# Hybrid attention and state-space encoder block on 8 cores: decay blocks masked by triangles first, B and C product multiplied in last from PSUM, with new orders on all engines

## The chip, the cores and the metric

One Trainium2 chip, 8 NeuronCores, one program on each. Cores 0 to 3 share one die, cores 4 to 7 the other. The metric is the device time in microseconds (us) of the slowest core; a run is one execution of the whole kernel, and the time given is the median of the runs. Engines are TensorE (PE), VectorE (DVE), ScalarE (ACT), GpSimd (POOL) and SyncE (SP), which only issues transfers here. They run five independent instruction streams that meet at semaphores.

## What is computed

One encoder layer over two sequences of 512 tokens, width 1024, all in float32. The part that the change touches is the intra-chunk part of the state-space branch:

```python
acum = jnp.cumsum(jnp.moveaxis(dt * a, 2, -1), axis=-1)
lower = jnp.tril(jnp.ones((CHUNK, CHUNK), dtype=bool))
seg = acum[..., :, None] - acum[..., None, :]
decay = jnp.exp(jnp.where(lower, seg, -jnp.inf))
cb = jnp.einsum('bclgn,bcsgn->bcgls', cm, bm)
y_diag = jnp.einsum('bcgrls,bcsgrp->bclgrp', cb[:, :, :, None] * decay, xdt)
...
y = y_fwd + y_bwd + d_skip.astype(jnp.float32).reshape(gr)[..., None] * xs
```

`xdt` is x times the step size dt. Around it stand: RMSNorm and one input projection; windowed attention; the state-space scans in both directions; a gated merge; cross-attention to 256 memory tokens; a SwiGLU feed-forward block of hidden width 2816; residual adds and a last norm.

## The kernel before

**Tiling.** Cores 0 to 3 take one sequence, 4 to 7 the other; each core owns one chunk of 128 tokens and recomputes what it needs of the other three ("slots" LEFT, OWN, RIGHT, FAR). There is no exchange between cores.

**Weights.** All weights stream from HBM as 100 units of 128x2048 floats (1 MB). SP issues them into a ring of five slots (`ring` tiles), later also into `late`, `tokens` and `work` tiles; a transfer waits until TensorE has used the unit that held its slot. ScalarE rounds each unit to fp32r (`w_hi`, L342, three buffers), VectorE computes the remainder (L348, called the low part here), and TensorE multiplies in three fp32r products, hi x hi, hi x lo and lo x hi (L366, L369, L370). TensorE waits for a unit's low part before it uses the unit.

**State-space branch.** It runs in four groups p = 0 to 3 of 8 heads, and the groups overlap with the projections. `project(g, i)` makes channel tile i of group g (units x, x, bc); two PSUM banks alternate, so that tile i+2 needs ScalarE's `read_tile(g, i)` (two copies, L1230). `pad` (POOL, L1853) fills the edges, `convolve` (DVE, four instructions of L2065) runs the taps, `silu` (ACT, L1302) follows, `conv_turn` (PE, L724) transposes and `read_turned` (ACT) copies out. Each `read_tile(g, i)` from i = 2 on waits for `convolve(g, i-2)`.

**Decay blocks, group p.** The running sums go to DRAM and come back spread over all partitions by two 512 KB transfers, `load_sums` (L425); `shift` (POOL, L1862) subtracts, `log_decay` (DVE, 8 instructions of L2083) takes the minimum, `decay` (ACT, Exp, L1230) exponentiates. Beside it: `correlate` (PE, L687) puts the product of B and C, 128x128, into PSUM bank 5; `mask` (DVE, two instructions of L2074) multiplies it by the upper and the lower triangle into `work_106`; `weigh_own` (POOL, two instructions of L1882, 128x1024) multiplies by dt; `both_ways` (DVE, L2088) adds the two; `decayed` (DVE, L2093) multiplies by the exponential; `diagonal` (PE, L700) uses the block. Then `finish_y` (L2118), `gate_y` (L2125, L2129), `turn_y` (PE, L614), `high_y` (ACT), `rest_y` (DVE, L1963) and `branch` (the units wb) follow.

**Order.** Every engine's order is written out by hand, as a list of calls at the end of its function; an engine that waits holds up all that stands behind in its list. The order has no other source.

**Start.** Tokens (four transfers of 512 KB), the first half of the first unit (L388), its second half (first L409) and the constants load first; `first_high(1)` (ACT, L324) and `first_low_rest` (POOL, L333) split the second half, which `project_early(1, 0)` needs.

Of the kernel before, what the change touches and what calls it, by code (L numbers as in the profile page):

```python
# [303 lines left out]
padded conv_step conv_done turned tm_ready own_ready xw_ready st_done st_ready cb_done cb_ready off_done off_read  # L304
# [77 lines left out]
def sync_program(sp, m, sem, landed, x_landed, dram):  # L382
# [35 lines left out]
    def load_sums(g):  # L418

        sp.wait_ge(sem["sums_stored"], 16)  # L420
        if g:
            sp.wait_ge(sem["m_ready"], g)
# [61 lines left out]
    load_taps()  # L484
    unit("x", 0, 1)
    unit("q", 0, 1)
    unit("q", 0, 0)
    unit("q", 1, 1)
    unit("q", 1, 0)
    unit("bc", 0)  # L490
    unit("z", 0, 0)
    load_reach()
    unit("x", 1, 0)
    unit("z", 0, 1)
    unit("x", 1, 1)
    unit("bc", 1)
    store_sums()
    load_sums(0)
    unit("z", 1, 0)
    unit("x", 2, 0)  # L500
    unit("z", 1, 1)
    load_sums(1)
    unit("wb", 0, 0)
    unit("wb", 0, 1)
    load_branch_gain()
    unit("bc", 2)
    unit("x", 2, 1)
    unit("z", 2, 0)
    unit("x", 3, 0)
    unit("z", 2, 1)  # L510
    unit("wb", 1, 0)
    load_sums(2)
    unit("wb", 1, 1)
    unit("x", 3, 1)
    unit("bc", 3)
    unit("z", 3, 0)
    unit("z", 3, 1)
    unit("k")
    unit("wb", 2, 0)
    unit("wb", 2, 1)  # L520
    load_sums(3)
    unit("v")
    unit("gate", 0, 0)
    unit("gate", 0, 1)
    unit("gate", 1, 1)
    unit("gate", 1, 0)
    unit("gate", 2, 0)
    unit("gate", 2, 1)
    unit("gate", 3, 0)
    unit("gate", 3, 1)  # L530
    load_memory_gain()
# [3 lines left out]
    unit("mk", 0)  # L535
    unit("mk", 2)
    unit("mk", 1)
    unit("wa", 0)
    unit("wa", 1)
    unit("mk", 3)  # L540
    load_gain("g_cross", 0)
    unit("wa", 3)
    unit("wa", 2)
    unit("mv", 0)
    unit("wo", 1)
    unit("wo", 0)
    load_resid()
    unit("wo", 2)
    unit("wo", 3)
    unit("wq", 0)  # L550
    unit("mv", 1)
    unit("wq", 1)
    unit("wq", 2)
    unit("wq", 3)
    unit("mv", 3)
    unit("wc", 0)
    unit("mv", 2)
    unit("wc", 2)
    unit("wc", 1)
    unit("gu", 0, 0)  # L560
    load_gain("g_ffn", 2)
    unit("gu", 0, 1)
    unit("wc", 3)
    unit("gu", 3, 1)
    unit("down", 1)
    unit("gu", 1, 1)
    unit("gu", 1, 0)
    unit("gu", 2, 1)
    unit("gu", 2, 0)
    unit("down", 2)  # L570
    unit("down", 0)
    unit("gu", 4, 1)
    unit("gu", 3, 0)
    unit("gu", 5, 1)
    unit("gu", 4, 0)
    unit("gu", 6, 1)
    unit("gu", 5, 0)
    unit("gu", 6, 0)
    unit("down", 3)
    unit("down", 6)  # L580
    unit("gu", 7, 1)
    unit("down", 4)
# [18 lines left out]
def tensor_program(pe, m, sem, w):  # L601
# [431 lines left out]
    conv_turn(1, 2)
    diagonal(0)
# [26 lines left out]
    project(3, 0)  # L1061
    project(3, 1)
    states(2, 0)
    branch(1, 0)
    branch(1, 1)
    states(2, 1)
    states(2, 2)
    project(3, 2)
    correlate(2)
    offsets(2, 0)  # L1070
    offsets(2, 1)
    conv_turn(3, 0)
# [13 lines left out]
    states(3, 0)  # L1086
    branch(2, 0)
    correlate(3)
    states(3, 1)
# [6 lines left out]
    offsets(3, 0)  # L1096
    offsets(3, 1)
# [22 lines left out]
    memory_keys(1, 1)  # L1120
    turn_probs(0, 0)
    turn_probs(0, 1)
    scores(1, 2)
    turn_probs(0, 2)
    scores(1, 4)
    memory_keys(2, 0)
    turn_probs(0, 3)
    memory_keys(2, 1)
    turn_probs(0, 4)
    scores(1, 6)  # L1130
# [59 lines left out]
    gate_up(3, 1)  # L1190
    turn_hidden(2)
    down(1)
# [9 lines left out]
    gate_up(6, 1)  # L1202
    turn_hidden(5)
    down(4)
    gate_up(7, 0)
    gate_up(7, 1)
    down(5)
    turn_hidden(6)
    gate_up(8, 0)
    gate_up(8, 1)  # L1210
    turn_hidden(7)
    down(6)
    gate_up(9, 0)
    turn_hidden(8)
    gate_up(9, 1)
    down(7)
    gate_up(10, 0)
    turn_hidden(9)
    gate_up(10, 1)
# [6 lines left out]
def scalar_program(act, m, sem, w, x_landed):  # L1226
# [123 lines left out]
    def unit(*name):  # L1350
        w.high(act, U[name])
# [192 lines left out]
    unit("q", 0, 0)  # L1544
    unit("q", 0, 1)
    silu(0, 0)
    copy_step_rows()
    rates()
    read_turned(0, 0)
    read_tile(0, 2)  # L1550
    magnitudes()
    unit("q", 1, 0)
    read_tile(0, 3)
    unit("q", 1, 1)
    unit("bc", 0)
    read_query(0)
    silu(0, 1)
    read_query(1)
    unit("z", 0, 0)
    silu(0, 2)  # L1560
    read_tile(0, 4)
    unit("z", 0, 1)
    read_turned(0, 1)
    read_turned_query(0)
    read_tile(0, 5)
    silu(0, 3)
    unit("x", 1, 0)
    read_turned(0, 2)
    unit("x", 1, 1)
    read_turned(0, 3)  # L1570
    silu(0, 4)
    sum_decays()
    read_turned_query(1)
    unit("bc", 1)
    read_z(0)
    keep_own(0)
    read_turned(0, 4)
    read_tile(1, 0)
    read_states(0, 0)
    silu(0, 5)  # L1580
    read_states(0, 1)
    read_tile(1, 1)
    decay(0)
    read_tile(1, 2)
    unit("z", 1, 0)
    silu(1, 0)
    read_tile(1, 3)
    unit("z", 1, 1)
    silu(1, 1)
# [1241 lines left out]
```

## Time and profile before

| | |
|---|---|
| median of 3 runs | 543.77 us (543.75 to 544.15) |
| the profiled execution, its own time | 540.93 us |
| its span, slowest core (core 1) | 539.1 us; all cores 536.3 to 539.1 us |
| TensorE, VectorE, ScalarE, GpSimd busy | 93%, 79%, 65%, 17% of the span |
| moved by DMA | 117.47 MB, mean 218 GB/s |
| granted TensorE clock, mean of core 1 | 0.988 |

The profile is one execution, shown for core 1. Between its span and its time lie 1.83 us outside of the first and last instruction. The median lies 2.84 us above the profiled execution, so a difference in us is worked out in the profile and then applied to the median. 0.2% of the time is 1.09 us.

### The profile page before, as it was taken

What the parts mean: (1) busy time and instruction counts of PE and PEld (TensorE: products, weight loads), DVE (VectorE), ACT (ScalarE), POOL (GpSimd) and SP (SyncE); (2) the same over time, 40 slices, a digit from 0 to 9 for tenths busy, and PEclk for the clock granted to TensorE, in tenths of its full rate; (3) what the DMA queues carried; (4) which work ended last, traced back from release to release, by engine and by line L of the source; (5) the groups of instructions that cost most, each with busy time, mean ns of one, the idle gap of its engine ahead of it and who ended that gap; (6) DMA issues with size and microseconds to landing.
All of it is one profiled execution on the core that took longest, in us unless ns stands there. A gap on an engine that the chain in (4) does not pass through costs nothing.

```text
span 539.1 us, 6908 instructions; the slowest of 8 cores (536.3 to 539.1 us)
## 1 busy us (share of the span) xinstructions
PE 503.3 (93%) x2673; PEld 420.6 (78%) x2673; DVE 426.9 (79%) x459; ACT 349.0 (65%) x415; POOL 92.2 (17%) x122
## 2 busy tenths in 40 slices
PE   2899999978999799999999899999999989999995
PEld 2888786667778677888977689978889868888784
DVE  1787886899979968999987977367865588988995
ACT  3885684466845538456677767645667688777773
POOL 0112031743453431535100000000000000000000
PEclk9999999989999889999999999999999999999999
DMA  8952934549242746275699961188989899799961
GB/s 202 319 179 102 297 117 117 198 138 308 100 157 78 131 181 235 78 172 219 224 291 324 332 240 74 56 259 268 319 268 278 264 346 334 260 290 342 340 237 40
DMA packets 18672, 117.47 MB, mean 218 GB/s; under 512 B 2192, under 2 KB 2640, under 8 KB 5968
## 3 DMA queue, kind: packets, MB, share of 16 engines
q1 hardware_dynamic: 18640, 117.03, 67.1%
q8 instruction: 21, 0.34, 0.3%
q14 instruction: 11, 0.09, 0.1%
HBM read 116.47 MB, written 0.56 MB: 217 GB/s over the span
## 4 chain that ended last, share of the span: by engine, by line
PE 69%; DVE 12%; DMA 10%; ACT 4%; issue 3%; POOL 1%; SPq 0%; DVEq 0%; ACTq 0%
PE ps L366 20%; PE ps L370 19%; PE ps L369 19%; DVE work L2065 4%; DMA late<-w_all_dram 3%; DVE ring L348 2%; DMA work<-x_all_dram 2%; PE ps L854 2%; DMA late<-mem_dram 2%; DMA work<-sums_dram 2%; ACT w_hi L342 1%; PE ps L680 1%; DMA ring<-w_all_dram 1%; PE ps L839 1%; PE ps L694 1%
## 5 line engine op out<-in xcount | busy, mean ns | idle before, releaser
L348 DVE TENSOR_TENSOR ring<-ring,w_hi 128x2048 fp32r<-128x2048 f32 x69 | 158.2, 2299 | 21.9 <-ACT w_hi L342 21.5
L342 ACT ACTIVATE w_hi<-ring 128x2048 fp32r<-128x2048 f32 x69 | 132.2, 1920 | 42.4 <-PE ps L370 33.0
L366 PE MATMUL ps<-tokens,w_hi 128*128 128x512 f32 (+2 forms) x288 | 104.8, 364 | 5.9 <-DVE ring L348 3.4
L369 PE MATMUL ps<-tokens,w_hi 128*128 128x512 f32 (+2 forms) x288 | 100.3, 348 | 0.0
L370 PE MATMUL ps<-tokens,ring 128*128 128x512 f32 (+2 forms) x272 | 96.0, 353 | 0.0
L1230 ACT ACTIVATE work<-ps 128x512 f32<-128x512 f32 (+3 forms) x88 | 47.3, 553 | 66.9 <-PE ps L370 25.2
L2065 DVE SCALAR_TENSOR_TENSOR work<-work,taps,work 128x512 f32<-128x512 f32 (+1 forms) x96 | 79.0, 824 | 5.5 <-POOL work L1853 2.8
L366 PEld LDWEIGHTS ps<-tokens,w_hi 128*128 128x128 f32 x288 | 56.3, 195 | 15.3 <-issue 8.9
L366 PE MATMUL ps<-w_hi,work 128*128 128x512 f32 x164 | 65.7, 400 | 1.8 <-DVE work L1963 1.8
L370 PE MATMUL ps<-w_hi,work 128*128 128x512 f32 x164 | 64.5, 393 | 0.0
L369 PEld LDWEIGHTS ps<-tokens,w_hi 128*128 128x128 f32 x288 | 56.3, 196 | 7.5 <-issue 1.2
L1853 POOL TENSOR_TENSOR work<-work,con 128x6 f32<-128x6 f32 (+1 forms) x88 | 41.2, 497 | 109.3 <-ACT work L1230 109.3
L370 PEld LDWEIGHTS ps<-tokens,ring 128*128 128x128 f32 x272 | 53.1, 195 | 6.7
L366 PE MATMUL ps<-w_hi,tokens 128*128 128x256 f32 (+1 forms) x168 | 57.9, 344 | 0.0
L370 PE MATMUL ps<-w_hi,tokens 128*128 128x256 f32 (+1 forms) x168 | 56.3, 335 | 0.0
L369 PE MATMUL ps<-ring,tokens 128*128 128x512 f32 (+1 forms) x136 | 47.0, 346 | 0.0
L366 PEld LDWEIGHTS ps<-w_hi,work 128*128 128x128 f32 x164 | 30.8, 188 | 9.1 <-DVE work L1963 2.3
L370 PEld LDWEIGHTS ps<-w_hi,work 128*128 128x128 f32 x164 | 30.8, 188 | 7.0
L348 DVE TENSOR_TENSOR late<-late,w_hi 128x2048 fp32r<-128x2048 f32 x14 | 32.0, 2288 | 4.6 <-ACT w_hi L342 4.6
L370 PEld LDWEIGHTS ps<-w_hi,tokens 128*128 128x128 f32 x168 | 31.6, 188 | 3.6
L366 PEld LDWEIGHTS ps<-w_hi,tokens 128*128 128x128 f32 x168 | 31.7, 189 | 3.4 <-issue 0.5
L342 ACT ACTIVATE w_hi<-late 128x2048 fp32r<-128x2048 f32 x14 | 27.0, 1926 | 9.3 <-PE ps L370 7.5
(208 smaller groups left out, 842.3 us busy)
## 6 DMA issues: line engine op xcount, KB each, us to landing
ring<-w_all_dram SPq DMA_DIRECT2D x69, 1024.0 KB, 8.1
late<-w_all_dram SPq DMA_DIRECT2D x14, 1024.0 KB, 11.4
tokens<-w_all_dram SPq DMA_DIRECT2D x11, 1024.0 KB, 14.4
work<-sums_dram SPq DMA_DIRECT2D x8, 512.0 KB, 7.9
work<-w_all_dram SPq DMA_DIRECT2D x4, 1024.0 KB, 15.0
work<-x_all_dram SPq DMA_DIRECT2D x4, 512.0 KB, 8.8
ring<-w_all_dram SPq DMA_DIRECT2D x2, 512.0 KB, 9.9
late<-g_ssm_dram SPq DMA_DIRECT2D x1, 1024.0 KB, 9.4
```

The costliest lines, as they stand in the source:

```text
L342: act.activation(m.w_hi[:, u % NR_HI], m.raw[SLOT[u]], ACT.Copy).then_inc(sem["w_hi_ready"], 1)
L348: dve.tensor_tensor(m.w_lo[SLOT[u]], m.raw[SLOT[u]], m.w_hi[:, u % NR_HI].bitcast(F32), ALU.subtract).then_inc(sem["w_lo_dve"], 1)
L366: mm = pe.matmul(out, l_hi, r_hi, start=start, stop=False)
L369: pe.matmul(out, l_hi, r_lo, start=False, stop=False)
L370: return pe.matmul(out, l_lo, r_hi, start=False, stop=stop)
L680: mm = pe.matmul(ps[:, 6 if a else 5], m.b_tm[:, OTHERS[a]], m.xs[:, OTHERS[a]], start=a < 2, stop=a != 1)
L694: pe.matmul(ps[:, 7 - a], m.conv_c, m.states[:, a], start=True, stop=True).then_inc(sem["off_done"], 1)
L839: mm = pe.transpose(ps[:, 6 + n % 2, i * P:(i + 1) * P], m.s_att[:, it, h, kb * P:(kb + 1) * P], ident)
L854: mm = pe.matmul(ps[:, 1, i * HD:(i + 1) * HD], m.pt[:, (3 * i + kb) // 4, c * P:(c + 1) * P], m.v_att[:, kb, g * HD:(g + 1) * HD], start= ...
L1230: act.activation(out, src, func, scale=scale).then_inc(sem[signal], 1)
L1853: pool.tensor_tensor(dst, src, mask, ALU.mult).then_inc(sem["padded"], 1)
L2065: dve.scalar_tensor_tensor(dst, src, m.taps[:, c:c + 1], dst, ALU.mult, ALU.add).then_inc(sem["conv_step"], 1)
```

## The change

In group p, `mask` goes. `weigh_own` takes the triangles from the constants instead of the masked product, so it no longer waits for TensorE. `both_ways` and `decayed` are as before, and a new step `times_cb` multiplies by the product of B and C, read from PSUM with one 128x1024 instruction:

```diff
-        pool.wait_ge(sem["cb_ready"], 2 * p + 2)
-        if p:
+        if p == 0:
+            pool.wait_ge(sem["con_landed"], 16)
+            pool.wait_ge(sem["dta_ready"], 1)
+        else:
             pool.wait_ge(sem["t_sum"], p)
             pool.wait_ge(sem["y_done"], p)
         for way, dst in ((1, m.tl), (0, m.tu)):
-            one = m.cb[:, way].unsqueeze(1).to_broadcast([P, GH, P])
+            tri = (CON_UP, CON_LOW)[way]
+            one = m.con[:, tri:tri + P].unsqueeze(1).to_broadcast([P, GH, P])
...
-    def mask(p):
-
-        dve.wait_ge(sem["cb_done"], p + 1)
-        if p:
-            dve.wait_ge(sem["masked"], 2 * p)
-        for way, tri in enumerate((CON_UP, CON_LOW)):
-            dve.tensor_tensor(m.cb[:, way], ps[:, 5, 0:P], m.con[:, tri:tri + P], ALU.mult).then_inc(sem["cb_ready"], 1)
-
...
     def decayed(p):
         dve.wait_ge(sem["e_ready"], p + 1)
         dve.wait_ge(sem["t_sum"], p + 1)
-        dve.tensor_tensor(m.tu, m.tu, m.fb[:, 0], ALU.mult).then_inc(sem["m_ready"], 1)
+        dve.tensor_tensor(m.tu, m.tu, m.fb[:, 0], ALU.mult).then_inc(sem["k_ready"], 1)
+
+    def times_cb(p):
+        dve.wait_ge(sem["cb_done"], p + 1)
+        dve.wait_ge(sem["k_ready"], p + 1)
+        cb = ps[:, 5, 0:P].unsqueeze(1).to_broadcast([P, GH, P])
+        dve.tensor_tensor(m.tu, m.tu, cb, ALU.mult).then_inc(sem["m_ready"], 1)
```

`load_sums(p+1)` now waits for `decayed(p)` by its new signal `k_ready`. The lists of calls of all five engines are rewritten. SP at the start and around group 1:

```diff
+    load_identity()
     tokens(0)
-    load_identity()
     tokens(1)
     first_half()
     tokens(2)
+    load_step_weights()
     load_token_gain()
     tokens(3)
+    load_constants()
+    load_taps()
     unit("x", 0, 0)
-    load_constants()
-    load_rows()
-    load_step_weights()
-    load_taps()
     unit("x", 0, 1)
...
     unit("z", 1, 1)
+    unit("wb", 0, 1)
     load_sums(1)
     unit("wb", 0, 0)
-    unit("wb", 0, 1)
```

ScalarE around group 0's exponential. `work_107` is the decay block, `work_100` the padded input of the convolution, `work_97` the convolved tiles, `work_102` and `work_105` turned tiles and states. Before:

```order
73 L1230 ACTIVATE work_107<-work_107 128x1024
74 L1230 ACTIVATE work_100<-ps 128x4x128
75 L1230 ACTIVATE work_97<-ps,taps 128x512
76 L342 ACTIVATE w_hi<-ring_51 128x2048
77 L1302 ACT_TABLE_LOAD
78 L1302 ACTIVATE work_97<-work_97,taps 128x512
```

After:

```order
71 L1302 ACTIVATE work_97<-work_97,taps 128x512
72 L1230 ACT_TABLE_LOAD
73 L1230 ACTIVATE work_107<-work_107 128x1024
74 L1230 ACTIVATE work_100<-ps 128x4x128
75 L1230 ACTIVATE work_97<-ps,taps 128x512
76 L1230 ACTIVATE work_102<-ps 128x4x128
```

`silu(1, 0)` moved ahead of `decay(0)` and `read_tile(1, 2)`, and a unit's high part (L342) moved away from between them.

VectorE from `log_decay(0)` to `gate_y(0)`. `work_109` and `work_108` are the two weighed blocks, `work_110` the offsets, `work_98` tile 4. Before:

```order
73 L2083 SCALAR_TENSOR_TENSOR work_107<-work_107,sums 128x128 x8
74 L2074 TENSOR_TENSOR work_106<-ps,con 128x128 x2
75 L2065 SCALAR_TENSOR_TENSOR work_97<-work_100,taps,work_97 128x512 x4
...
85 L2065 SCALAR_TENSOR_TENSOR work_97<-work_100,taps,work_97 128x512 x4
86 L2065 SCALAR_TENSOR_TENSOR work_98<-work_100,taps,work_98 128x512 x4
87 L348 TENSOR_TENSOR ring_58<-ring_53,w_hi 128x2048
88 L2118 TENSOR_TENSOR y<-y,ps 128x512
89 L2125 TENSOR_TENSOR y<-y,zs 128x512
90 L2129 TENSOR_TENSOR work_110<-y,late_59 128x512
91 L348 TENSOR_TENSOR ring_54<-ring_49,w_hi 128x2048
```

After:

```order
81 L2083 TENSOR_TENSOR work_109<-work_109,work_108 128x1024
82 L2088 TENSOR_TENSOR work_109<-work_109,work_107 128x1024
83 L2094 TENSOR_TENSOR work_109<-work_109,ps 128x1024
...
86 L2068 SCALAR_TENSOR_TENSOR work_97<-work_100,taps,work_97 128x512 x4
87 L348 TENSOR_TENSOR ring_57<-ring_52,w_hi 128x2048
88 L348 TENSOR_TENSOR ring_58<-ring_53,w_hi 128x2048
89 L2119 TENSOR_TENSOR y<-y,ps 128x512
90 L2126 TENSOR_TENSOR y<-y,zs 128x512
91 L2130 TENSOR_TENSOR work_110<-y,late_59 128x512
92 L2068 SCALAR_TENSOR_TENSOR work_98<-work_100,taps,work_98 128x512 x4
```

The masks are gone, the multiplication from PSUM (L2094) is new, and tile 4's convolution moved from ahead of `gate_y(0)` to behind it. On TensorE `turn_y(0)` moved from behind `project(2, 0)` to ahead of `conv_turn(1, 3)`, `diagonal(0)` from behind the units z of group 1 to ahead of them.

GpSimd, from `shift(0)` on. Before:

```order
31 L1862 TENSOR_TENSOR work_107<-work_107,sums 128x1024
...
36 L1871 TENSOR_TENSOR y<-work_103,rows 128x512
...
41 L1882 TENSOR_TENSOR work_108<-work_106,dt 128x1024
42 L1882 TENSOR_TENSOR work_109<-work_106,dt 128x1024
```

After:

```order
31 L1862 TENSOR_TENSOR work_107<-work_107,sums 128x1024
...
40 L1885 TENSOR_TENSOR work_108<-con,dt 128x1024
41 L1885 TENSOR_TENSOR work_109<-con,dt 128x1024
...
46 L1871 TENSOR_TENSOR y<-work_103,rows 128x512
```

`skip(0)` (L1871) moved from ahead of the weighing to behind it. Two `pad` calls stand ahead of the weighing in both.

## Rows read from the trace of the kernel before

**Rows 1.** Page, part 1: busy us (share of the span) and instructions of each engine.

```profile
PE 503.3 (93%) x2673; PEld 420.6 (78%) x2673; DVE 426.9 (79%) x459; ACT 349.0 (65%) x415; POOL 92.2 (17%) x122
```

**Rows 2.** Waits of TensorE: engine, line <- releaser: us in total, times, longest us.

```profile
PE ps L785 <- DVE work L1974: 9.6, 2, 7.8
PE ps L366 <- DVE ring L348: 3.4, 3, 1.7
PE ps L614 <- DVE work L2129: 1.6, 1, 1.6
```

**Rows 3.** Windows of 20 us: busy by engine, then PE clock, DMA share, GB/s.

```profile
100.00:120.00 20.00, 15.89 (x73) 12.73 (x72) 19.47 (x20) 10.33 (x13) 9.69 (x11) 0.91 0.32 103
120.00:140.00 20.00, 18.26 (x102) 15.40 (x102) 19.61 (x28) 12.22 (x16) 6.30 (x10) 1.00 0.74 250
180.00:200.00 20.00, 17.22 (x67) 13.53 (x66) 17.26 (x24) 6.44 (x11) 7.58 (x7) 0.83 0.77 196
```

**Rows 4.** Windows of 2 us, same columns, on the clock after two stalls.

```profile
188.00:190.00 2.00, 2.00 (x7) 1.54 (x6) 0.67 (x1) 0.00 (x0) 2.00 (x1) 0.50 1.01 307
300.00:302.00 2.00, 0.35 (x4) 0.11 (x1) 2.00 (x3) 1.66 (x4) 0.00 (x0) 1.00 1.05 360
```

**Rows 5.** Timeline of group 0's decay block: start us, us, engine, line, count [idle before].

```profile
94.09 1.90 POOL L1862 TENSOR_TENSOR work<-work,sums 128x1024 f32<-128x1024 f32 x1 [10.89 <-DMA work<-sums_dram]
98.92 0.47 DVE L2074 TENSOR_TENSOR work<-ps,con 128x128 f32<-128x128 f32 x2
99.32 6.13 DVE L2065 SCALAR_TENSOR_TENSOR work<-work,taps,work 128x512 f32<-128x512 f32 x4
99.47 4.64 POOL L1882 TENSOR_TENSOR work<-work,dt 128x1024 f32<-128x1024 f32 x2 [0.42 <-DVE work L2074]
107.47 3.11 DVE L2065 SCALAR_TENSOR_TENSOR work<-work,taps,work 128x512 f32<-128x512 f32 x4
110.50 1.22 DVE L2088 TENSOR_TENSOR work<-work,work 128x1024 f32<-128x1024 f32 x1
```

**Rows 6.** The same timeline, ScalarE and TensorE, up to the 4.11 us stall.

```profile
99.03 1.06 ACT L1230 ACTIVATE work<-work 128x1024 f32<-128x1024 f32 x1 [1.52 <-DVE work L2083]
106.61 1.91 ACT L342 ACTIVATE w_hi<-ring 128x2048 fp32r<-128x2048 f32 x1
108.54 1.28 ACT L1302 ACT_TABLE_LOAD   x1
109.83 0.72 ACT L1302 ACTIVATE work<-work,taps 128x512 f32<-128x512 f32 x1
110.61 1.11 PE L724 MATMUL ps<-con,work 128*128 128x128 f32 x4 [4.11 <-ACT work L1302]
```

**Rows 7.** Timeline around `project(2, 0)`.

```profile
125.71 3.20 DVE L2065 SCALAR_TENSOR_TENSOR work<-work,taps,work 128x512 f32<-128x512 f32 x2
131.04 0.68 DVE L2118 TENSOR_TENSOR y<-y,ps 128x512 f32<-128x512 f32 x1
131.27 0.47 PE L366 MATMUL ps<-tokens,w_hi 128*128 128x512 f32 x1 [1.74 <-DVE ring L348]
133.09 2.28 DVE L348 TENSOR_TENSOR ring<-ring,w_hi 128x2048 fp32r<-128x2048 f32 x1
```

**Rows 8.** Timeline from the masks of group 1 to `project(3, 0)`.

```profile
151.91 0.49 DVE L2074 TENSOR_TENSOR work<-ps,con 128x128 f32<-128x128 f32 x2 [2.57 <-PE ps L687]
186.02 0.77 PE L366 MATMUL ps<-tokens,w_hi 128*128 128x512 f32 x1 [1.20 <-DVE ring L348]
```

**Rows 9.** The start: the first unit's second half issued, its landing, split; a window.

```profile
7.15 0.97 SPq L409 DMA_DIRECT2D ring<-w_all_dram  x1
DMA to landing us min/median/max: 9.5/9.5/9.5
18.81 1.11 ACT L324 ACTIVATE w_hi<-ring 128x1024 fp32r<-128x1024 f32 x1
16.00:18.00 2.00, 2.00 (x10) 2.00 (x11) 1.97 (x8) 2.00 (x6) 0.00 (x0) 1.00 0.81 150
```

More of the change, by code:

```diff
@@ L522, in sync_program @@
     unit("v")
+    unit("gate", 0, 1)
     unit("gate", 0, 0)
-    unit("gate", 0, 1)
+    unit("gate", 1, 0)
     unit("gate", 1, 1)
-    unit("gate", 1, 0)
     unit("gate", 2, 0)
@@ L1544, in scalar_program @@
     unit("q", 0, 0)
+    silu(0, 0)
     unit("q", 0, 1)
-    silu(0, 0)
     copy_step_rows()
+    read_tile(0, 2)
     rates()
-    read_turned(0, 0)
-    read_tile(0, 2)
     magnitudes()
+    silu(0, 1)
     unit("q", 1, 0)
@@ L1912, in gpsimd_program @@
     pad(1, 2)
+    skip(0)
     pad(1, 3)
     pad(1, 4)
+    shift(1)
     pad(1, 5)
-    shift(1)
-    pad(2, 0)
     weigh_others(1, 0)
@@ L2401, in vector_program @@
     unit("x", 1, 0)
+    convolve(0, 5)
     running_sums()
@@ L2404, in vector_program @@
     rest_query(0)
+    unit("x", 1, 1)
     rest_query(1)
-    unit("x", 1, 1)
     unit("bc", 1)
-    convolve(0, 5)
     log_decay(0)
-    mask(0)
+    read_offset(0, 0)
     convolve(1, 0)
-    read_offset(0, 0)
     read_offset(0, 1)
     convolve(1, 1)
+    unit("z", 1, 0)
     both_ways(0)
     decayed(0)
-    unit("z", 1, 0)
+    times_cb(0)
     convolve(1, 2)
     join_offsets(0)
+    convolve(1, 3)
     unit("z", 1, 1)
-    convolve(1, 3)
-    convolve(1, 4)
     unit("x", 2, 0)
@@ L2425, in vector_program @@
     gate_y(0)
+    convolve(1, 4)
+    log_decay(1)
     unit("wb", 0, 0)
-    log_decay(1)
+    rest_y(0)
     convolve(1, 5)
-    rest_y(0)
     unit("wb", 0, 1)
@@ L2432, in vector_program @@
     unit("x", 2, 1)
-    mask(1)
-    unit("bc", 2)
     read_offset(1, 0)
     read_offset(1, 1)
+    both_ways(1)
+    unit("bc", 2)
     convolve(2, 1)
     unit("z", 2, 0)
-    both_ways(1)
+    decayed(1)
     convolve(2, 2)
     convolve(2, 3)
-    unit("z", 2, 1)
-    decayed(1)
+    times_cb(1)
     convolve(2, 4)
     join_offsets(1)
+    unit("z", 2, 1)
     finish_y(1)
@@ L2448, in vector_program @@
     unit("x", 3, 0)
+    unit("wb", 1, 0)
+    unit("wb", 1, 1)
     rest_y(1)
-    unit("wb", 1, 0)
+    convolve(2, 5)
     log_decay(2)
-    convolve(2, 5)
-    unit("wb", 1, 1)
     convolve(3, 0)
     unit("x", 3, 1)
+    unit("bc", 3)
     convolve(3, 1)
-    unit("bc", 3)
     unit("z", 3, 0)
-    mask(2)
     read_offset(2, 0)
@@ L2463, in vector_program @@
     both_ways(2)
+    decayed(2)
     join_offsets(2)
-    decayed(2)
+    times_cb(2)
     convolve(3, 3)
@@ L2483, in vector_program @@
     unit("gate", 0, 1)
+    unit("gate", 1, 0)
     decayed(3)
-    unit("gate", 1, 0)
     unit("gate", 1, 1)
+    times_cb(3)
     read_offset(3, 0)
@@ L2558, in vector_program @@
     scale_resid(1, 0)
+    unit("wq", 0)
     add_mixer(1)
```

389 lines of the change are left out of this document (194 added, 195 removed).

## The prediction, made before the changed kernel was run

> **What bounds the kernel now.** I read the shares first: TensorE is busy for 503.3 of 539.1 us [rows 1], so only some 36 us can be won or lost without changing its own work, which the change leaves alone but for the order. Then I read TensorE's waits [rows 2]. Its first products wait for the tokens (9.6 us), which no order can spare much of. What lies in reach of this change is in the state-space groups: 4.1 us once for `silu(1, 0)` [rows 6], 3.4 us in three waits for low parts of units, 1.6 us once for `gate_y(1)`. Third, the windows [rows 3]: from 100 to 140 us VectorE is busy 39.1 of 40 us, and there TensorE is not. So between 96 and about 186 us VectorE's queue sets the pace, and elsewhere TensorE does. Fourth, the clock: TensorE is granted 0.91 from 100 to 120 us and 0.83 from 180 to 200 us [rows 3]; in the worst 2 us it is 0.50, its lower level of 1.2 GHz [rows 4]. A mean of 0.83 over 20 us is 6.8 us at half speed, or 3.4 us lost. Of these I count 2.9 us as work (the rest falls into waiting). The cost of a stall therefore may be twice that of the wait itself.
>
> **Step 1, instructions.** Per group the change removes two masks, 0.47 us together [rows 5], and adds one 128x1024 instruction with a PSUM operand. The trace has no such instruction. The same shape from SBUF takes 1.22 us [rows 5], a half-width one from PSUM 0.68 us [rows 7], so 1.15 to 1.36 us bound it, and I take 1.2. Net +0.7 us of VectorE per group, +2.9 us in all. In groups 0 to 2 it lies in the bound queue; in group 3 I cost it at nothing, covered by the gate projections on TensorE; without this cover it is 0.7 us. The new semaphore and the third pass cost no other engine anything. A gain from the algebra alone exists only where `weigh_own` was waiting for the masks: 0.42 us in group 0 [rows 5].
>
> **Step 2, group 0 up to the stall.** The sums come back at 94.1 us as before, and `log_decay(0)` ends at 98.9 [rows 5]. `weigh_own(0)` now starts at about 98.0 instead of 99.5, since `skip(0)` (1.15 us) and the wait are behind it. Before, its two instructions ran for 4.64 us beside `convolve(1, 0)`, which took 6.13 us where the next one takes 3.11 [rows 5]: 3.0 us of hold-up. The hold-up remains, half of it now on `log_decay(0)`. VectorE: 98.9 + 1.5 + 0.65 (`read_offset(0, 0)`) + 3.1 + 1.5 = 105.6 us, against 105.45 before. The rule behind it is in the Trainium skill, "SBUF — State Buffer", in its points on the shared pair of ports: a VectorE instruction with two SBUF inputs and a GpSimd instruction that reads SBUF exclude each other, for the whole instruction of whoever came first. By that rule the new PSUM multiplication, with one SBUF input, is not held up and holds nothing up, nor did the masks, so the hold-up moves and does not grow; were it held up like a convolution, each group would cost up to 2 us more.
>
> Then ScalarE. Before: `read_tile(1, 2)`, a high part of 1.91 us, a table load of 1.28 us, and `silu` of 0.72 us stood between, so that TensorE waited from 106.5 to 110.61 [rows 6]. Now `silu(1, 0)` follows at once, 106.3 us, and TensorE turns the tile at 106.5. But the exponential and its table are now in front of `read_tile(1, 2)`, which `project(1, 4)` needs: 106.3 + 1.3 + 1.05 + 1.15 = 109.8 us. Before, the table load for Exp ran in idle time and Exp itself at 99.03 [rows 6]. So the 4.1 us wait becomes one of about 2.9 us one step later, and `project(1, 4)` starts at 109.8 instead of 111.05: **1.2 us ahead**. The Trainium skill ("ScalarE: Activation LUTs", What ACT_TABLE_LOAD costs) speaks against this order: a switch of tables costs a load of 1.28 us and a drain of 1.38 us, 2.66 together. By that, `project(1, 4)` would start at 111.2 and nothing would be won here. The trace shows the load of 1.28 us and the activation 1.29 us after its start, with no drain between [rows 6], so I stay with 109.8.
>
> **Step 3, to `project(2, 0)`.** VectorE from 105.6 us: offset and add 1.4, convolution 3.1, low part 2.2, `both_ways` 1.15, `decayed` 1.15, `times_cb` 1.2, convolution 3.1, join 0.7, convolution 3.1, two low parts 4.4, `finish_y` and `gate_y` 2.1. That is 23.6 us, so y is gated at 129.2, against 133.1 before (the low part behind it starts at 133.09 [rows 7]). The difference is the convolution of tile 4, moved behind, which cost 3.1 + 1.6 us of hold-up by `shift(1)` (two instructions of it took 3.20 [rows 7]), less 0.75 of step 1. TensorE now needs y at this place: it is through with the units z at about 127.7 and waits 1.5 us. It starts `project(2, 0)` at about 130.2 instead of 131.27 [rows 7], with `turn_y(0)` already done, 0.45 us more. **1.6 us ahead.** What is late here is y, not a unit.
>
> **Step 4, to `project(3, 0)`.** VectorE before needed from 133.1 us to 185.9 (end of the low part of x(3, 0), for which TensorE waited [rows 8]), 52.8 us, of which it was idle for 3.7: 2.57 as the head of its queue, the mask, waited for TensorE's correlation [rows 8], and three times 0.3 to 0.5. Now the stretch has tile 4's convolution more (3.1), 1.2 - 0.5 for the new multiplication, and the hold-up by `shift(1)`, 1.6; 54.5 us of work. The mask's wait is gone. A new one comes, about 1.2 us: the low part of z(2, 0) asks for a high part that stands in ScalarE's list behind `read_tile(2, 2)`, which TensorE releases at about 158. 129.2 + 54.5 + 1.2 = 184.9 us against 186.02: **1.1 us ahead**. `load_sums(1)` is now behind wb(0, 1) on SP, which waits for `project(1, 5)`, 118.2 us; with 1 MB ahead and up to 10 us to land it comes back by about 128 to 132, and `log_decay(1)` asks at 132.3 + 1.6; I cost it at nothing, covered by that convolution; the late end of it costs 1.5 us.
>
> **Step 5, the clock.** The slow stretch after 183 us followed TensorE waits of 1.58 and 1.20 us [rows 2, 8] with transposes between. By my walk three waits remain there, on the low part of z(2, 1), on `gate_y(1)` and on x(3, 0), together some 3 us but more spread. After the same length of waiting at 300 us the clock stayed at 1.00 [rows 4]. So either may happen. I take the kept clock as slightly likelier: **2.9 us**.
>
> **Step 6, the start.** The second half of the first unit was issued at 7.15 and landed 9.5 us later, at 16.65 [rows 9], and ScalarE took it up at 18.8 [rows 9]. Now 780 KB (step weights, constants, taps) stand ahead of it. At 330 GB/s, between the rates of two busy windows [rows 4], that is 2.4 us, landing at 19.1, and **0.4 us lost**; at the 150 GB/s of the window from 16 us [rows 9] it is 5.2 us, landing at 21.9, and 3.0 us lost. The identity ahead of the tokens costs nothing; the third transfer binds the first products, and what is ahead of it is the same.
>
> Behind 190 us I find only permutations whose steps TensorE covers, and in the feed-forward block a list of transfers with fewer blocked issues; from -0.5 to +0.5 us, taken as 0.
>
> **Sum.** -1.1 - 2.9 + 0.4 = -3.6 us: the profiled 540.93 would be 537.3, and the median 543.77 would be **540.2 us**.
>
> **Rivals.** (B) The clock falls again after the waits at 177 to 185 us. Everything else as above: -0.7, **543.1 us**. For it: three waits stand there. Against it: they are shorter and further apart. (C) VectorE's queue gains more: hold-ups miss each other and neither y nor a high part is late, so that group 2 starts with the 1.6 us ahead and the waits of 3 us there go as well: **538.2 us**. Against it: 39.1 of 40 us busy. (D) Slower: the second half of the first unit lands late. Every us that it lands after 18.8 us delays all of TensorE's later work, up to 3.0 us; with the clock as in B that is -1.1 + 3.0, **545.7 us**; it decides from a landing at about 20 us. For it: the bytes in front are certain. Against: only the slowest stretch of the start is so slow. (E) The change does nothing that counts, since the weighing still stands behind `shift(0)` on GpSimd, which waits for the transfer, so that it cannot use the idle 10.9 us [rows 5]; the multiplication's 0.7 us on three groups eats the reordering: **544.0 us**.
>
> **How the numbers follow.** Forecast 0.43, B 0.22, C 0.12, D 0.12, E 0.11. 0.2% (1.09 us) is about what a measurement can tell from no change. Faster by more: forecast, C, and a third of B, 0.62. Within: the rest of B and most of E, 0.23. Slower: D and a part of E, 0.15. The range reaches from C, less 0.4, to below D's full price: 537.8 to 544.9.
>
> **What would show it.** Right: no TensorE wait on L1302 near 106 us but one on a copy of ScalarE at about 107 to 110; a wait on the gating at about 128; clock 1.00 from 180 to 200 us; the PSUM multiplication at 1.2 us. Wrong: a wait at 22 us on GpSimd's split of the first unit; a clock below 0.9 after 185; VectorE idle by more than 2 us before z(2, 0); a TensorE wait of over 1 us behind 200 us that was not there.

## The result, and the profile after

The changed kernel takes 546.6 us beside 543.8 us before, the medians of all 20 runs of each. The ratio is 1.0057 with an interval of 1.0045 to 1.0069, so about 3.1 us **slower**, where 3.6 us faster was forecast. The time also lies above the range. The ratio and the numbers below leave out runs and cores in which a whole die showed a lower clock.

What ends last is the slowest of eight cores, and the first view to open is the list of cores, here of the changed kernel's profiled execution (547.66 us):

```profile
core 0: 545.9 us, clock 0.984
core 1: 537.0 us, clock 0.990
core 2: 538.2 us, clock 0.984
core 3: 541.9 us, clock 0.988
core 4: 529.4 us, clock 0.994
core 5: 538.3 us, clock 0.990
core 6: 540.6 us, clock 0.984
core 7: 544.4 us, clock 0.984
```

In the profiled executions the cores ended within 2.8 us of each other before and within 16.5 us now, and the fastest is 6.9 us ahead of the fastest of before. So there are two losses: the cores' mean, and the scatter around it. The 2.8 us of the profiled execution are unusually little: over all runs the cores of the kernel before end 6 to 8 us apart in the mean, those of the changed one 13. Below, the scatter is given by one number, the slowest core less the mean of the eight: 3.0 to 4.1 us for the kernel before on three chips, 5.6 and 6.0 us for the changed one in its two sets of runs.

TensorE's waits in the changed kernel, core 0 (columns as in [rows 2]):

```profile
PE ps L785 <- DVE work L1977: 10.1, 1, 10.1
PE ps L366 <- DVE ring L348: 5.8, 5, 3.5
PE ps L366 <- DVE tokens L1982: 3.3, 1, 3.3
PE ps L724 <- ACT work L1230: 3.2, 2, 1.7
PE ps L724 <- ACT work L1302: 1.7, 2, 1.5
```

The waits at the start are longer: 9.6 us in two waits before, 10.1 us in one now [rows 2]. The waits for low parts of units are five in place of three, with one of 3.5 us in place of 1.7. The windows of 20 us, changed kernel, core 0 (columns as in [rows 3], PE clock third from the end) show where:

```profile
100.00:120.00 20.00, 19.19 (x105) 15.95 (x104) 19.40 (x19) 9.60 (x12) 10.00 (x11) 1.00 0.22 61
180.00:200.00 20.00, 18.24 (x79) 13.19 (x77) 14.88 (x17) 8.37 (x13) 8.48 (x9) 1.00 0.81 211
200.00:220.00 20.00, 16.46 (x64) 12.22 (x63) 17.99 (x17) 11.08 (x13) 7.59 (x13) 0.91 0.29 106
```

The two windows in which TensorE was short before, 100 to 120 and 180 to 200 us, are better: busy 19.19 us for 15.89, clock 1.00 for 0.83 [rows 3]. The new hole is from 200 to 220 us. Before, the same window was full (kernel before, core 1):

```profile
200.00:220.00 20.00, 20.00 (x83) 14.69 (x82) 15.23 (x14) 14.63 (x16) 8.11 (x12) 1.00 0.43 158
```

To see where eight cores gain or lose, I counted TensorE's 2673 matmuls and took the start of the nth in each core. Means over the cores in us, one profiled execution each:

| kernel | 300th | 600th | 900th | 1050th | last |
|---|---|---|---|---|---|
| before | 66.1 | 133.4 | 201.2 | 231.7 | 531.6 |
| changed | 67.2 | 131.8 | 200.1 | 233.1 | 532.9 |
| changed, again | 67.5 | 132.5 | 200.7 | 234.5 | 535.3 |

The changed kernel is 1.1 us behind at 66 us, 1.6 us ahead at 132, still 1.1 us ahead at 200, and then needs 33.0 us where 30.5 sufficed. (The two lists differ in their order, so the nth matmul is not everywhere the same piece of work.)

That stretch, changed kernel, core 0 (timeline as in [rows 5]):

```profile
166.16 12.44 SPq L409 DMA_DIRECT2D ring<-w_all_dram  x3
178.70 2.36 SPq L425 DMA_DIRECT2D work<-sums_dram  x2
195.37 1.90 POOL L1862 TENSOR_TENSOR work<-work,sums 128x1024 f32<-128x1024 f32 x1 [9.47 <-DMA work<-sums_dram]
197.30 3.74 DVE L2078 SCALAR_TENSOR_TENSOR work<-work,sums 128x128 f32<-128x128 f32 x8 [2.56 <-POOL work L1862]
200.97 6.28 DVE L2068 SCALAR_TENSOR_TENSOR work<-work,taps,work 128x512 f32<-128x512 f32 x4
201.72 4.20 POOL L1885 TENSOR_TENSOR work<-con,dt 128x1024 f32<-128x1024 f32 x2
207.17 4.49 DVE L348 TENSOR_TENSOR ring<-ring,w_hi 128x2048 fp32r<-128x2048 f32 x2
209.60 0.47 PE L366 MATMUL ps<-tokens,w_hi 128*128 128x512 f32 x1 [3.54 <-DVE ring L348]
```

Read it from the bottom. TensorE stands for 3.54 us before `project(3, 2)`, because the low part of unit x(3,1) starts only at 207.17. Ahead of it on VectorE is `convolve(3, 0)`, which takes 6.28 us and not 3.11, as `weigh_own(2)` (L1885) runs on GpSimd at the same time. Ahead of that is `log_decay(2)`, 3.74 us and not 2.19, beside `weigh_others`, after a wait for `shift(2)`. And `shift(2)` waits 9.47 us for the sums of group 2. Seven of eight cores wait for this low part, for 1.8 to 3.5 us; core 4 does not, and it is the fast one. In the list of SyncE, `load_sums(2)` has moved from ahead of the units wb(1,1) and x(3,1) to behind them. Of the three units in the first line, wb(1,0), x(3,1) and wb(1,1), the last two find no free slot until about 178 us, so the sums are issued at 178.70, although `decayed(1)`, for which they wait by their own signal, ended at 167.6 us. The second lands 16.2 us after its issue, at 195.3. Before, on the same core, `decayed(1)` ended at 174.1, the sums were issued at 174.22, and the second landed 7.9 us after its issue.

### The profile page after: what moved, and what is told of

Same layout as the page of the kernel before. It is cut to its first block, busy times and chain, and to the rows that moved or that the text cites. A ratio compares the mean times of both kernels' runs of the same rounds, so it can differ in the third digit from the quotient of the medians.

```text
span 545.9 us, 6906 instructions; the slowest of 8 cores (529.4 to 545.9 us)
## 1 busy us (share of the span) xinstructions
PE 506.4 (93%) x2673; PEld 422.6 (77%) x2673; DVE 431.0 (79%) x455; ACT 347.4 (64%) x415; POOL 87.7 (16%) x122
## 4 chain that ended last, share of the span: by engine, by line
PE 64%; DVE 16%; DMA 13%; ACT 3%; issue 2%; SPq 1%; POOL 1%; DVEq 0%
PE ps L366 19%; PE ps L370 18%; PE ps L369 18%; DVE work L2068 6%; DMA work<-sums_dram 4%; DMA ring<-w_all_dram 4%; DVE ring L348 3%; DMA work<-g_mix_dram 2%; DMA late<-mem_dram 2%; PE ps L854 2%; DVE work L2078 2%; PE ps L839 1%; PE ps L694 1%; PE ps L614 1%; ACT w_hi L342 1%
## 5 line engine op out<-in xcount | busy, mean ns | idle before, releaser
L342 ACT ACTIVATE w_hi<-ring 128x2048 fp32r<-128x2048 f32 x69 | 132.3, 1919 | 45.0 <-PE ps L370 25.3
L2068 DVE SCALAR_TENSOR_TENSOR work<-work,taps,work 128x512 f32<-128x512 f32 (+1 forms) x96 | 80.7, 841 | 4.7 <-POOL work L1853 2.1
L1853 POOL TENSOR_TENSOR work<-work,con 128x6 f32<-128x6 f32 (+1 forms) x88 | 39.3, 477 | 103.6 <-ACT work L1230 103.6
L342 ACT ACTIVATE w_hi<-late 128x2048 fp32r<-128x2048 f32 x14 | 26.9, 1924 | 5.4 <-PE ps L370 5.4
```

The source lines that it names most:

```text
L342: act.activation(m.w_hi[:, u % NR_HI], m.raw[SLOT[u]], ACT.Copy).then_inc(sem["w_hi_ready"], 1)
L1853: pool.tensor_tensor(dst, src, mask, ALU.mult).then_inc(sem["padded"], 1)
L2068: dve.scalar_tensor_tensor(dst, src, m.taps[:, c:c + 1], dst, ALU.mult, ALU.add).then_inc(sem["conv_step"], 1)
```

## The experiments

**Theory.** The late sums of group 2 make the stall; a second, smaller loss is the start; the algebra costs what its instruction costs. **Rivals:** the multiplication and the hold-ups on VectorE as such (A); the start, which scatters the cores (S). The theory is called T below.

All runs in one table, each against the kernel before on the same chip. "Cores' mean" is the difference of the mean span of the cores, "over mean" the slowest core less the mean (before: 3.0 to 4.1).

| run | ratio, interval | cores' mean, us | over mean, us |
|---|---|---|---|
| changed, again | 1.0078 (1.0051 to 1.0106) | +1.3 | 6.0 |
| sums2_early | 0.9944 (0.9912 to 0.9976) | -2.7 | 3.7 |
| start_back | two runs, 547.5 and 548.1 beside 545.5 | -0.5 | 5.6 |
| both | 0.9888 (0.9853 to 0.9923) | -4.4 | 2.2 |
| both, again | two runs, 540.4 and 541.5 beside 546.2 | -4.5 | 3.8 |
| algebra_only | 1.0051 (1.0021 to 1.0082) | +2.6 | 3.8 |
| before_sums2_late | 0.9994 (0.9977 to 1.0010) | -0.9 | 3.7 |
| before_start | 1.0020 (0.9997 to 1.0044) | +1.4 | 2.9 |
| weigh2_late | 0.9992 (0.9954 to 1.0030) | -1.2 | 5.2 |
| x31_first | 1.0022 (0.9984 to 1.0060) | -0.9 | 6.4 |
| masks012 | 0.9975 (0.9960 to 0.9991) | -1.4 | 3.3 |
| masks01 | 0.9869 (0.9822 to 0.9916) | -6.0 | 3.5 |

The means are good to 0.5 to 1.4 us. They use every core that counts; for start_back the cores of its two runs alone would give +0.4 and not -0.5.

> The changed kernel itself once more, as the measure for the runs beside it. Every theory: ratio to the kernel before 1.0045 to 1.0069 as first measured, the wait of 2.0 to 3.7 us for the low part of x(3,1) at about 205 us on six to eight cores, and cores that end 10 to 16 us apart.

It did as before, at a ratio of 1.0078: the stall is there on seven cores, 2.0 to 3.5 us, and the cores end 13.7 us apart in the profiled execution.

**1. The sums of group 2 early again.**

```diff
     unit("wb", 1, 0)
+    load_sums(2)
     unit("x", 3, 1)
     unit("wb", 1, 1)
-    load_sums(2)
```

> The changed kernel with one line moved: on SyncE the two transfers of load_sums(2) go ahead of the units x(3,1) and wb(1,1) again. Theory T (the loss comes mostly from these late sums: shift(2) then weighs into the convolutions and TensorE waits 2.0 to 3.7 us for the low part of x(3,1) at about 205 us on seven of eight cores): that wait is gone or under 1 us, the second sums land by about 188 us instead of 195.4, and the time falls by 2.5 to 4 us against the changed kernel, to a ratio of 0.998 to 1.001 against the kernel before. Rival A (the added multiplication and the hold-ups of the new order on VectorE): the wait stays above 2 us and the ratio stays at 1.005 to 1.006. Rival S (the start and the scatter of the cores): the wait goes, but the slowest core still ends at 543 us or later, ratio 1.003 to 1.005.

The stall is gone on all eight cores and the ratio is 0.9944: faster than the kernel before, and better than any theory said. The cores' mean gains 4.0 us on the changed kernel's (+1.3 to -2.7), and the scatter falls as well. Rivals A and S fall as the main cause. The same place, core 0:

```profile
166.32 0.80 SPq L425 DMA_DIRECT2D work<-sums_dram  x2
184.53 3.95 POOL L1862 TENSOR_TENSOR work<-work,sums 128x1024 f32<-128x1024 f32 x1
193.42 2.19 DVE L2078 SCALAR_TENSOR_TENSOR work<-work,sums 128x128 f32<-128x128 f32 x8
195.53 3.11 DVE L2068 SCALAR_TENSOR_TENSOR work<-work,taps,work 128x512 f32<-128x512 f32 x4
198.81 5.80 POOL L1885 TENSOR_TENSOR work<-con,dt 128x1024 f32<-128x1024 f32 x2
200.23 2.62 DVE L348 TENSOR_TENSOR ring<-ring,w_hi 128x2048 fp32r<-128x2048 f32 x1 [1.60 <-ACT w_hi L342]
```

The sums are issued at 166.32 us, 12.4 us earlier than in the changed kernel and 7.9 us earlier than in the kernel before, and have landed by 177.2 (188 was expected). So the edit does more than undo a delay: with the new orders the place ahead of x(3,1) is much earlier than it was. `shift(2)` no longer waits, so GpSimd and VectorE pass this place at other times: the convolution is over when the weighing begins, and now GpSimd is the one held up, 5.80 us, for which TensorE does not wait. From the 900th to the 1050th matmul the cores need 29.8 us where the changed kernel needs 33.0. Of these 3.2 us, 2.2 are the stall in the mean of eight cores and about 0.9 are work at half clock behind it, 3.4 us on each of four cores.

**2. The old start.** SyncE's list up to z(0,1) as before: the token gain ahead of the step weights, and constants, rows, step weights and taps behind x(0,0).

> The changed kernel with the order of SyncE's transfers of the kernel before up to z(0,1): token gain ahead of the step weights, constants, rows, step weights and taps behind x(0,0). Theory T: TensorE's first product is back at 15.8 us (17.1 on core 0 of the changed kernel), the waits of 1.0 to 1.7 us at 21 us for GpSimd's split are gone, all cores are 1.0 to 1.5 us earlier at 35 us, and 1 to 1.5 us of that are left at the end, ratio 1.003 to 1.004. Rival A: ratio 1.005 to 1.006, since what is won at the start is lost to VectorE's queue by 130 us, where the changed kernel was ahead anyway. Rival S: the start makes the scatter, so the spread between fastest and slowest core falls from 15 to below 6 us and the ratio to 1.000 or less.

The first half of the expectation came, a little smaller: 66.4 us at the 300th matmul for 67.2, and 130.9 at the 600th for 131.8; the wait for GpSimd's split, 0.4 to 1.7 us on six cores of the changed kernel, is left on two with 0.45 us. The stall at 203 us remains, 1.9 to 3.5 us on all eight cores. Only two runs count, so the end says little; that the cores end 11 and 13 us apart, where S wanted less than 6, speaks against S.

**3. Both.**

> Both edits together: load_sums(2) ahead of x(3,1), and the start of the kernel before. Theory T: the two are independent and add, 3.5 to 5.5 us less than the changed kernel, ratio 0.995 to 1.000. Rival A: above 1.003. Rival S: the spread of the cores is below 6 us and the ratio below 0.997.

4.4 and, on another chip, 4.5 us ahead of before in the cores' mean; 1.7 us of it is the start (-2.7 to -4.4). The ratio of 0.9888 is below the 0.995 to 1.000 of T, whose size was thus too small. It is also what S had said here: a ratio below 0.997 and, in these two runs, cores that end 5.5 us apart in the mean. On the other chip they end 9 us apart, and S has against it that the old start alone left the scatter at 5.6 us.

> The changed kernel with load_sums(2) early and the old start once more, on the chip of the runs beside it: ratio 0.985 to 0.993 as first measured.

**4. The algebra alone,** in the orders of before (mask out, triangles into the weighing, the multiplication directly behind `decayed`).

> The kernel before with the new algebra alone: the masks go, the weighing takes the triangles, and the multiplication by the product of B and C from PSUM stands right behind decayed in each group; every other order is as before. Theory T: 1.2 minus 0.5 us more of VectorE per group, on the path in groups 0 to 2, so 0 to 2 us slower, ratio 1.000 to 1.004, with the 4.1 us wait at 106 us still there. Rival A (the algebra itself is the loss): ratio 1.005 or more. A third answer, below 0.998, would say that the mask's own waits (2.57 us in group 1) were worth more than the multiplication.

Ratio 1.0051, cores' mean +2.6 us: by its number this goes to A (1.005 or more), with an interval that reaches into the range of T. The trace shows the price of one multiplication (core 2, VectorE; the lines are `decayed`, `times_cb` and the next low part):

```profile
107.69 1.23 DVE L2088 TENSOR_TENSOR work<-work,work 128x1024 f32<-128x1024 f32 x1
109.02 1.22 DVE L2094 TENSOR_TENSOR work<-work,ps 128x1024 f32<-128x1024 f32 x1
110.16 2.28 DVE L348 TENSOR_TENSOR ring<-ring,w_hi 128x2048 fp32r<-128x2048 f32 x1
```

The multiplication needs what `decayed` makes, and starts 109.02 - 107.69 = 1.33 us after it; the low part, which needs neither, follows 1.14 us later. Without the multiplication (kernel before, core 2) the low part follows `decayed` after 1.14 us, so the multiplication adds 1.33 us to the queue, against 0.4 to 0.5 for the masks: 0.9 us in each of three groups in which VectorE sets the pace, 2.7 us by this sum. That the loss comes in three such parts is not shown: in the profiled executions it is 1.6 us at the 600th matmul already, behind one multiplication, and 2.0 us at the 900th. The weighing, free of the masks, starts at 95.32, beside the same convolution, and costs it the same 6.14 us. So the algebra in the old orders is a loss by its own, and what speeds the kernel up comes with the orders.

**5. The late sums in the kernel before.**

```diff
     unit("wb", 1, 0)
-    load_sums(2)
     unit("wb", 1, 1)
     unit("x", 3, 1)
+    load_sums(2)
```

> The kernel before with one edit: load_sums(2) goes behind the units wb(1,1) and x(3,1) on SyncE. Theory T (the place of these two transfers alone makes the stall): the second lands at about 193 to 196 us, shift(2) falls later, and TensorE waits 1 to 3 us more between 195 and 210 us on most cores; ratio 1.002 to 1.006. Rival L (late sums hurt only together with the new lists, in which weigh_own(2) and the low part of x(3,1) stand otherwise): no wait above 1 us there, ratio 0.999 to 1.001.

Theory T fell in this form: no wait, ratio 0.9994. Core 0 of it:

```profile
189.47 1.90 POOL L1862 TENSOR_TENSOR work<-work,sums 128x1024 f32<-128x1024 f32 x1 [7.76 <-DMA work<-sums_dram]
197.13 3.11 DVE L2065 SCALAR_TENSOR_TENSOR work<-work,taps,work 128x512 f32<-128x512 f32 x4
201.79 2.29 DVE L348 TENSOR_TENSOR ring<-ring,w_hi 128x2048 fp32r<-128x2048 f32 x1 [1.55 <-ACT w_hi L342]
```

The sums are late here too (7.76 us of waiting), but the convolution takes 3.11 us, since the weighing of group 2 is still held back by the masks until 214 us, and on VectorE there was even idle time ahead of the low part. That suggests that two things are needed: late sums, and a weighing that no longer waits. This run alone does not settle it, as its sums are less late: `shift(2)` starts at 187.2 us in the mean of the cores, where it is 191.2 in the changed kernel, and the landing at 193 to 196 us that was expected did not come. The next run tests it.

**6. Two more cures, with the sums left late.** On GpSimd:

```diff
     pad(3, 1)
-    weigh_own(2)
     pad(3, 2)
     skip(2)
+    weigh_own(2)
```

> The changed kernel with the sums of group 2 still late and one edit on GpSimd: weigh_own(2) goes behind pad(3,2) and skip(2), to about 212 us, where the masks had held it. Theory T2 (the stall at 203 us comes from two things together, late sums and the weighing that, freed of the masks, now holds up the convolution and the low part of x(3,1)): the pair of low parts takes 4.6 us instead of 6.2, the wait for x(3,1) falls from 2.0 to 3.7 us to 0 to 1 us, and the cores' mean falls by 2 to 3.5 us, ratio 0.999 to 1.002. Rival (the late sums alone): the wait stays at 2 to 3.7 us, ratio 1.005 to 1.008.

Core 6 of it beside core 0 of the changed kernel above: the same late sums, the same 3.74 us of `log_decay(2)`, but then

```profile
194.68 1.90 POOL L1862 TENSOR_TENSOR work<-work,sums 128x1024 f32<-128x1024 f32 x1 [9.26 <-DMA work<-sums_dram]
200.28 3.10 DVE L2068 SCALAR_TENSOR_TENSOR work<-work,taps,work 128x512 f32<-128x512 f32 x4
203.29 4.49 DVE L348 TENSOR_TENSOR ring<-ring,w_hi 128x2048 fp32r<-128x2048 f32 x2
205.73 0.47 PE L366 MATMUL ps<-tokens,w_hi 128*128 128x512 f32 x1 [0.34 <-DVE ring L348]
```

The 3.18 us that the convolution no longer loses are nearly the 3.20 us by which the wait is shorter (3.54 to 0.34), though that closeness is partly luck, as these are two cores of two executions. None of cores 4 to 7, the ones that count here, waits for over 0.4 us. On VectorE:

```diff
     log_decay(2)
-    convolve(3, 0)
     unit("x", 3, 1)
+    convolve(3, 0)
```

> The changed kernel, sums still late, with one edit on VectorE: the low part of x(3,1) goes ahead of convolve(3,0), behind log_decay(2). Theory T2: the low part is ready 3 to 5 us earlier and the wait at 203 us is gone; project(3,2) then asks for read_tile(3,2), which asks for the convolution, so at most 1 us comes back there; ratio 1.000 to 1.003. Rival (what is late is TensorE's own chain, the states and the branch): the wait only changes its name and the ratio stays at 1.005 to 1.008.

No wait of over 0.5 us on that low part on any core. From the 900th to the 1050th matmul the cores need 30.0 us with the first edit, 29.9 with the second, 29.8 with early sums, and 33.0 to 34.5 without any (changed kernel twice, start_back). So the chain that makes the stall is shown link by link. The interval of the second ratio, 0.9984 to 1.0060, still touches its rival's 1.005; there the trace decides. But both edits cure only the mean, by 2.5 and 2.2 us, where early sums gave 4.0; the slowest core still lies 5.2 and 6.4 us over it.

**7. The start in the kernel before.**

> The kernel before with the changed kernel's order of SyncE's transfers up to z(0,1). Theory T: the cores are 1.0 to 1.5 us later at 35 us and at 100 us; since VectorE sets the pace from 96 to 190 us and its work is not later by as much, 0.5 to 1.5 us of it are left at the end, ratio 1.001 to 1.003. Rival: the start is absorbed by 130 us, ratio 0.999 to 1.001.

Mean +1.4 us, as expected, and no more scatter (2.9). It comes from two sides. In the changed kernel the token gain is late (core 0; the same line has no wait in the kernel before), and with it TensorE's first product, 17.10 us for 14.99 on this core, 15.5 for 14.9 in the mean of the cores:

```profile
15.96 2.30 ACT L1230 ACTIVATE tokens<-ps,work 128x256 fp32r<-128x256 f32 x6 [1.05 <-DMA work<-g_mix_dram]
17.10 0.55 PE L366 MATMUL ps<-tokens,w_hi 128*128 128x256 f32 x1 [3.33 <-DVE tokens L1982]
```

and the second half of the first unit is late (core 1):

```profile
20.31 1.07 ACT L324 ACTIVATE w_hi<-ring 128x1024 fp32r<-128x1024 f32 x1 [0.79 <-DMA ring<-w_all_dram]
23.87 0.39 PE L366 MATMUL ps<-tokens,w_hi 128*128 128x256 f32 x1 [1.47 <-POOL ring L333]
```

**8. The old algebra in the new orders.** Both edits of 3, and the masks again in groups 0 to 2 (then in 0 and 1 only), with the correlation moved ahead again on TensorE.

> The new orders with load_sums(2) early and the old start, but with the old algebra in groups 0 to 2: two masks of 0.47 us behind the correlation, the weighing waits for them, no multiplication from PSUM; group 3 keeps the new algebra. Theory T (the new orders are what wins, and the multiplication costs what the new algebra alone cost in the old orders, 2.6 us as the mean of the undisturbed cores): 1 to 3 us faster than the same kernel with the new algebra, ratio 0.983 to 0.988. Rival O (the new orders are possible only because the weighing doesn't wait for TensorE's correlation): slower than that kernel by 1 to 4 us, with TensorE or VectorE waiting for the masks, ratio 0.990 to 0.998.

> As the run before, but groups 0 and 1 with the old algebra (masks of 0.47 us, correlation early, no multiplication from PSUM), groups 2 and 3 with the new. Theory: the old algebra in groups 0 to 2 was 2.9 us ahead at project(3,0) and lost it at the correlation of group 2, where TensorE waited 2.6 us for the states; here the gain stays, 2 to 3 us faster than the kernel beside it, ratio 0.981 to 0.987. Rival (the gain is eaten elsewhere, by the clock or by the weights, which TensorE then overtakes): the two are within 0.5 us.

With the masks in three groups the ratio is 0.9975, which is in the range of rival O. The wait is not for the masks, though: TensorE waits for ScalarE's copy of the states at the correlation of group 2 (core 0; 2.2 us on all eight), which was moved ahead together with the masks. Its clock is halved for eight products behind it on three cores.

```profile
196.42 0.46 PE L687 MATMUL ps<-work,work 128*128 128x128 f32 x2 [2.21 <-ACT work L1230]
```

With them in two groups it is 0.9869, cores' mean -6.0 beside -4.5 of the kernel beside it. The 1.5 us, with an uncertainty of 1.1, are less than the 2 to 3 that were expected and more than the rival's 0.5, and about the 1.8 us that the two multiplications cost; by the trace alone (529.2 and 528.9 us at the last product) the two are equal. This is the fastest kernel of the case, by 1.3% against before, and "both" is with it within the error.

## Why the prediction was wrong

**What failed** is one sentence: "Behind 190 us I find only permutations whose steps TensorE covers, ... taken as 0". One of them was not such: `load_sums(2)` moved behind two transfers of 1 MB that wait for free slots until about 178 us. TensorE then waits 1.8 to 3.5 us for a low part between 203 and 210 us on seven cores, a term that the sum had at nothing. I had priced the same move for `load_sums(1)` with its late end and had not asked the question again one group later. It is the last of the prediction's own signs of being wrong, a new wait of over 1 us behind 200 us. With that one line put back the cores' mean falls by 4.0 us and the slowest core by 2.3 us more, 6.3 of the 6.7 us between the forecast (-3.6) and the result (+3.1). These are differences over two chips, good to some 1.5 us, and that they fit so well is partly luck: steps 5 and 6 below were off too, and the edit does more than undo the delay.

- **Step 1 (algebra).** Right. 1.2 us forecast, 1.218 us measured as the mean of four; +0.7 us per group became 0.9, since the chained instruction takes 1.33 us of the queue. The Trainium skill ("SBUF — State Buffer", SBUF: two separate sides, the points on the shared pair of ports) would have it that GpSimd does not hold this instruction up; the trace agrees, none of the four was stretched, and that of group 1 (core 0, 1.21 us) ran beside GpSimd from its start to its end. Rival E's claim that the algebra has nothing to give was right too, and more: alone it is 2.6 us slower.
- **Step 2 (the 4.1 us wait).** The wait went, as forecast, and `project(1, 4)` starts at 107.1 us in the mean of the cores where it was 108.3, 1.3 us ahead for 1.2 forecast. (Core 1, on which I worked, had the second longest wait of eight that go from 1.8 to 4.1 us, and started at 111.37 and not at the 111.05 of the sum.) The hold-up did not fall on `log_decay(0)`, which took 2.19 us on all cores. The wait in the old one's place was sized wrong: forecast 2.9 us at `project(1, 4)`, measured 0.8 and 0.9 us on two cores and none on six. ScalarE's chain came out as worked out (core 0: `silu` at 105.60, table load at 106.34, exponential at 107.63), but TensorE came later by itself (108.4 us on core 0, where 106.5 was forecast), and waited at `conv_turn(1, 2)` instead, 1.3 us in the mean of eight cores at about 119 us. The rule on table loads that was weighed here (the Trainium skill, "ScalarE: Activation LUTs", What ACT_TABLE_LOAD costs) would have put 1.38 us of drain between; the trace has the exponential 1.29 us after the start of the load, so the trace decides against it.
- **Step 3 (to `project(2, 0)`).** The 1.6 us at the 600th matmul look like the 1.6 forecast, but that is luck. `project(2, 0)` itself starts at 128.6 us in the mean of the cores, where it was 128.3; with `turn_y(0)` already done that is about level, and the lead comes back within it, where before the clock was at half on five cores between 126 and 132 us. With the old start the lead is 2.5 us at the 600th, so the new start took 0.9 of it. TensorE's wait for y was 1.2 to 2.8 us on five cores, where 1.5 was forecast.
- **Step 4 (to `project(3, 0)`).** Right in its number: 1.1 us forecast, and over eight cores it starts at 183.2 where it was 184.4. But the wait for `gate_y(1)`, 1.58 us on all eight cores before, is gone, where I had kept it. I found no cost of `load_sums(1)`.
- **Step 5 (the clock).** Right that it is kept, oversized in its price: before, five cores had 6 to 14 products at half clock between 181 and 192 us, now none [rows 3, 4]. The 2.9 us are those of core 1; in the mean of the cores the lead grows from 1.1 us at `project(3, 0)` only to 2.2 at the 860th matmul. My comparison with 300 us also held for core 1 and not for most: on six of the eight cores before, the clock was at half between 298 and 307 us. And the stall of 203 us brought such a stretch back on four cores between 203 and 214 us.
- **Step 6 (start).** Right cause, undersized: 0.4 us forecast, 1.1 to 1.7 measured. The second half of the first unit reached ScalarE at 20.3 us on core 1, between the 19.1 and the 21.9 of the two rates. What I left out: the token gain behind the step weights.
- **Rivals.** D named the right sign with the wrong place: the start cost 1.1 to 1.7 us, the late sums 4.0 in the mean. B, C and E did not occur, and C's price does not follow from its own terms: 1.6 and 3 us on top of 2.9 less 0.4 would give 536.7 and not 538.2. No rival was about a transfer that moves on SyncE late in the groups.
- **The metric.** I worked out one core and applied it to the slowest. At the 900th matmul the mean of the cores was 1.1 us ahead, while the slowest stood at 205.1 us and the slowest of before at 204.2: the metric sees the latter.

What stays open is how late sums scatter the cores. It goes with them: all four kernels that have them in the new orders lie 5.2 to 6.4 us over their mean, all others 2.2 to 4.1 (three of these values rest on two runs each). But no run shows what picks the late core, nor why early sums gain 1.5 to 1.8 us more in the mean than the two other cures. Other waits that only some cores have are at 75 to 77 us (0.9 to 1.7 us, only with the new start, on half of the cores) and at 148 to 152 us (1.2 to 1.6 us).

## What to carry to other kernels

Where a large reordering is read, go through every transfer on the issuing queue that another engine waits for, and ask for each, in each repetition, what is now ahead of it: the one that I skipped cost more than all that I had worked out. Look at its issue as well as its landing: two units without a free slot ahead of it held it back by 11 us before a byte moved. If an instruction is freed of a wait, look at what it will run beside, because the old wait may have kept it apart from an instruction that it holds up. And keep the algebra and the order apart: here the new orders were worth 6 us and more by the runs of masks01 and both, hidden under one misplaced transfer, a late start and an algebra that loses by itself.

## What the hardware showed that I had not expected

- **The hold-up can fall on either side, and only one side matters.** When GpSimd's weighing starts within the convolution (201.72 us, the convolution at 200.97), the convolution takes 6.28 us and the weighing 4.20. When it starts behind the convolution and meets the low part, the weighing takes 5.80 and the low part 2.62. Convolution, weighing and one low part take 12.7 us together in the first case and 11.5 in the second; on VectorE the hold-up becomes a stall of TensorE, on GpSimd it does not. That a pair of 512 KB transfers lands at 195.3 us and not at 177.2 decides which.
- **What one wait of 2.2 us costs is not settled.** masks012 and masks01 differ by the third group's algebra and by the place of its correlation on TensorE. The first has a wait of 2.2 us there and one of 1.3 us at 232 to 237 us, both on all eight cores, that the second has not. Their last products are 1.8 us apart in the profiled executions, and their cores' means, each against the kernel before on its own chip, 4.6 us.
- **A gain for the mean can be invisible.** Core 4 of the changed kernel, without the stall, ended at 529.4 us; by the slowest core nothing of that is to be seen. The stall is not all that sets it apart: with early sums no core has the stall, and the fastest ends at 535.4 us. Core 4 also had no stretch at half clock before 427 us.
